# Token norm: VectorE pre-adds the squares of chunks k and k + 4, TensorE sums four chunks in place of eight

**Profiler page.** How to read it: one execution, slowest core, us unless ns; L and a number is a source line. 1 busy time by engine, 2 the same in 40 slices (tenths; PEclk the granted TensorE clock), 3 DMA queues, 4 the chain that set the end, 5 groups by cost and what they waited for, 6 DMA issues and landing times.

```text
span 1141.3 us, 18590 instructions; the slowest of 8 cores (1135.9 to 1141.3 us)
## 1 busy us (share of the span) xinstructions
PE 1087.8 (95%) x5854; PEld 529.7 (46%) x5854; DVE 580.8 (51%) x1005; ACT 544.8 (48%) x980; POOL 39.7 (3%) x56
## 2 busy tenths in 40 slices
PE   3899989989899999999999999999999999999998
PEld 1344446666543644444444444444444444444443
DVE  2467867676656644444444374525161607070706
ACT  3677778888789422222222346242515160606060
POOL 0000010000032000000000000000000000000000
PEclk9899999999999999999999999999999999999999
DMA  8935631341196762211120740040404040404007
GB/s 287 233 112 197 197 71 36 59 84 46 25 155 122 153 107 38 37 25 18 32 38 1 221 75 1 1 74 1 75 1 74 1 74 1 75 1 74 1 6 290
DMA packets 28140, 89.01 MB, mean 78 GB/s; under 512 B 2576, under 2 KB 14992, under 8 KB 21648
## 3 DMA queue, kind: packets, MB, share of 16 engines
q0 software_dynamic: 7072, 36.96, 18.9%
q1 hardware_dynamic: 20976, 50.86, 14.4%
HBM read 110.10 MB, written 12.58 MB: 107 GB/s over the span
## 4 chain that ended last, share of the span: by engine, by line
PE 83%; ACT 6%; issue 4%; DVE 4%; DMA 1%; ACTq 0%; SPq 0%; DVEq 0%
PE ps L782 19%; PE ps L770 19%; PE ps L706 15%; PE ps L747 5%; PE ps L720 5%; PE ps L517 4%; PE ps L717 2%; PE ps L543 2%; PE ps L487 2%; PE ps L480 2%; PE ps L556 2%; DVE arena L996 2%; DMA arena<-w_qkv 1%; ACT arena L904 1%; ACT arena L882 1%
## 5 line engine op out<-in xcount | busy, mean ns | idle before, releaser
L1205 DVE TENSOR_TENSOR arena<-ps,arena 128x512 f32<-128x512 f32 x256 | 176.7, 691 | 255.9 <-PE ps L782 223.2
L770 PE MATMUL ps<-arena 128*128 128x512 bf16 x1024 | 222.6, 379 | 0.0
L782 PE MATMUL ps<-arena 128*128 128x512 bf16 x1024 | 222.3, 379 | 0.0
L969 ACT ACTIVATE arena<-ps 128x512 f32<-128x512 f32 x128 | 76.4, 597 | 242.4 <-PE ps L770 241.9
L706 PE MATMUL ps<-arena 128*128 128x512 bf16 x768 | 181.4, 379 | 0.0
L770 PEld LDWEIGHTS ps<-arena 128*128 128x128 bf16 x1024 | 100.3, 98 | 120.8
L782 PEld LDWEIGHTS ps<-arena 128*128 128x128 bf16 x1024 | 100.1, 98 | 120.9
L935 ACT ACTIVATE arena<-ps,vec 128x512 f32<-128x512 f32 x96 | 66.1, 689 | 179.4 <-PE ps L706 179.4
L1170 DVE TENSOR_TENSOR arena<-arena,ps 128x512 f32<-128x512 f32 x96 | 66.0, 688 | 130.5 <-PE ps L720 94.2
L706 PEld LDWEIGHTS ps<-arena 128*128 128x128 bf16 x768 | 75.1, 98 | 90.3
L882 ACT ACTIVATE arena<-ps 128x512 bf16<-128x512 f32 (+1 forms) x184 | 86.1, 554 | 7.1 <-PE ps L543 6.6
(11 more groups left out here) (114 smaller groups left out, 958.6 us busy)
## 6 DMA issues: line engine op xcount, KB each, us to landing
arena<-xT SPq DMA_DIRECT2D x23, 1024.0 KB, 5.9
arena<-w_ff POOLq DMA_DIRECT2D x16, 1024.0 KB, 11.4
arena<-w_gate POOLq DMA_DIRECT2D x8, 1024.0 KB, 8.5
y<-arena SPq DMA_DIRECT2D x15, 512.0 KB, 4.2
arena<-w_qkv SPq DMA_DIRECT2D x6, 1024.0 KB, 14.7
xscratch<-arena SPq DMA_DIRECT2D x64, 64.0 KB, 2.1
arena<-xscratch SPq DMA_DIRECT2D x2, 2048.0 KB, 20.9
arena<-nabias POOLq DMA_DIRECT2D x4, 832.0 KB, 7.9
```

What stands on the lines that cost most here:

```text
L770: ins = e.matmul(ff_bank(g)[:], lhsT=w1s[s][:, k, fc * 128:(fc + 1) * 128], rhs=h2T[:, k, tb * 512:(tb + 1) * 512], start=(k == 0), stop=( ...
L782: ins = e.matmul(ff_bank(g)[:], lhsT=w2s[s][:, fc, d * 128:(d + 1) * 128], rhs=aTs[s][:, fc, tb * 512:(tb + 1) * 512], start=(fc == 0), st ...
L969: e.activation(out=t, in_=ff_bank(48 * grp + i)[:], func=AF.Relu).then_inc(a_rl, 1)
L1205: e.tensor_tensor(out=x1[tb][:, d, :], in0=ff_bank(g)[:], in1=x1[tb][:, d, :], op=ALU.add).then_inc(v_f2, 1)
```

**Timings so far.**

- time, median of 3 runs (lowest): 1138.89 us (1138.86 us)
- the profiled execution's own time: 1142.86 us
- span of its slowest core (core 5): 1141.3 us
- spans of the 8 cores: 1135.9 to 1141.3 us
- TensorE busy, of the span: 1087.8 us (95%)
- VectorE busy: 580.8 us (51%)
- ScalarE busy: 544.8 us (48%)
- the chain that ended last, by engine: TensorE 83%, ScalarE 6%, issue 4%, VectorE 4%

**Task.**

```python
def rmsnorm(x, g):
    xf = x.astype(jnp.float32)
    y = xf * lax.rsqrt(jnp.mean(xf * xf, axis=-1, keepdims=True) + EPS)
    return (y * g.astype(jnp.float32)).astype(x.dtype)

h = rmsnorm(x, norm1_g)            # (4, 4096, 1024)
z = h @ w_in                       # neighbourhood q/k/v | Fourier input | memory q | gates
mem_kv = rmsnorm(mem, mem_norm_g) @ w_mem_kv
# neighbourhood attention, Fourier mixing, memory attention, gated merge:
x = x + merged @ w_out
x = x + relu(rmsnorm(x, norm2_g) @ w_ff1)**2 @ w_ff2
```

**Change tried.** For blocks 3 to 16, once ScalarE has squared the block, VectorE adds the second half of `sq` (chunks 4 to 7) onto the first half (chunks 0 to 3), in place and in bf16. TensorE waits for this add (`v_sq`) instead of for the squares (`a_sq`), and runs 4 matmuls over the first half. Blocks 0 to 2 stay as they were. On VectorE the add stands one item ahead of the item after which TensorE sums the block.

```diff
+ADD_AFTER = {i - 1: n for i, n in SUMS_AFTER.items() if n >= 3}
+HALVED = 3
...
+        v_sq = sem("v_sq")
...
             def token_sums(n):
                 out = ps[7][:, (n % 2) * 256:(n % 2) * 256 + 256]
+                nk = 4 if n >= HALVED else 8
                 if n == 0:
                     e.wait_ge(a_sq, 1)
+                elif n < HALVED:
+                    e.wait_ge(a_sq, n + 2)
                 else:
-                    e.wait_ge(a_sq, n + 2)
+                    e.wait_ge(v_sq, n - HALVED + 1)
                 if n >= 1:
                     e.wait_ge(a_ln, n)
-                for k in range(8):
+                for k in range(nk):
...
-                    ins = e.matmul(out, lhsT=ones, rhs=sq[n % 2][:, k * 256:(k + 1) * 256], start=(k == 0), stop=(k == 7))
+                    ins = e.matmul(out, lhsT=ones, rhs=sq[n % 2][:, k * 256:(k + 1) * 256], start=(k == 0), stop=(k == nk - 1))
                 ins.then_inc(p_ss, 1)
...
+            def add_squares(n):
+                e.wait_ge(a_sq, n + 2)
+                e.tensor_tensor(out=sq[n % 2][:, 0:1024], in0=sq[n % 2][:, 0:1024], in1=sq[n % 2][:, 1024:2048], op=ALU.add).then_inc(v_sq, 1)
...
                 if i in CAST_AFTER:
                     cast_w(CAST_AFTER[i])
+                if i in ADD_AFTER:
+                    add_squares(ADD_AFTER[i])
```

**Effect.** The kernel now needs 1.5% more time.

The changed kernel took 1158.24 us (median of 4 runs, 1157.39 to 1158.91). Against the kernel before the ratio is 1.0152, with a 95% interval of 1.0116 to 1.0187: about 17 us slower by the ratio (19 us against the 1138.89 us of the table before). Runs in which the cores of a die took clearly longer at a lower clock than the rest are left out of all ratios and times from here on. The time is that of the slowest core; the span of the median core over these runs is 1154.7 us, against 1136.8 us in the runs of the kernel before that were taken beside the experiments, 17.9 us more.

A forecast was written before the change was run, and what follows sets the result against it. No engine alone was taken to set the pace: TensorE, ScalarE and VectorE hand items on in a ring. Losses of 2.5, about 1.7 and perhaps 0.5 us, given as about +4.5 us, made 1143 us (1137 to 1149 in 8 of 10 cases).

The forecast's parts named there:

- Removed matmuls, 0.43 us a block and 6.1 us of TensorE in all: Block sums on TensorE: dropping 4 of 8 matmuls in 14 blocks saves 0.43 us a block, 6.1 us in all.
- 9.7 us of VectorE work, mostly in idle time: On VectorE: 14 added adds of about 0.69 us each, 9.7 us in all, mostly in its idle time.
- The new wait in one block, 1.1 us: Block 10: VectorE's add ends at about 106.63 us, so TensorE starts its sums 1.1 us later than at 105.53.
- 0.25 us of loss a block for 10 blocks, and 0.7 us for two or three more: Loss from late sums: 2.5 us over 10 blocks, about 1.7 us over two or three where TensorE itself paced.
- 0.5 us more for a full VectorE between 120 and 140 us: VectorE, busy 18.28 of 20 us there, is filled by two or three more adds, costing perhaps 0.5 us more.
- The strongest rival of the prediction, 1132.8 us with TensorE pacing the stage: VectorE is early enough to hide the waits, TensorE paces, 6.1 us come off: 1132.8 us; no separate chance given.

**Why the prediction was wrong.**

The forecast was 1143 us (1137 to 1149), slower by 4.5 us; it became 1158.24 us, slower by about 17 us. The direction was right, and so was the mechanism in the main: TensorE waits for the add. The size of that wait over all blocks was far too small, and a fall of TensorE's clock was left out.

**The main cause of the measured loss** is that TensorE's block sums wait for the add, and the add stands late in VectorE's in-order list. TensorE waited 21.3 us for adds that it did not wait for before. With this wait alone (all eight matmuls, and a fill of 0.06 us in the add's place) the kernel was slower by a ratio of 1.0098, so 11 of the 17 us; with adds of 896 of the 1024 columns but no wait of TensorE for them it was not slower at all, 1.0000 (0.9984 to 1.0015); and with the adds moved to directly behind the scaling of the block before, all else as in the change, the ratio was 1.0014 (0.9986 to 1.0042). The rest of the loss comes with the add's own 0.68 us, which lengthens each such wait (21.3 us in place of 14.4), and with matmuls at the lower clock, 4.0 us on core 5; eight matmuls with a wait for the add took 1162.6 us, and with a wait for the fill 1152.57 us. How these 10 us divide between wait and clock is not shown. The halved sums give back some 4 us (1158.24 us).

**Removed matmuls, 0.43 us a block and 6.1 us of TensorE in all:** right as busy time (19.0 to 12.8 us), and rightly counted only against the wait, not as a gain of its own. With four matmuls and neither add nor wait (half of the squares left out) the ratio was 1.0001 (0.9974 to 1.0029): in the later blocks TensorE was done 0.43 us sooner in each round, and its idle time ahead of the next head sum grew from 0.36 to 0.79 us. In the earlier blocks a short stretch at a lower clock, which six of the eight cores don't have before, also took from the gain. TensorE's busy share of 95% says nothing about this. The Trainium skill, page "Perfetto Trace Analysis", section "Identifying the Most-Contended Engine", warns that matmul busy time is no good measure of how close a kernel is to its limit; this case agrees so far that TensorE was busy for 18.97 of the 20 us from 100 to 120 us before, and 56 fewer matmuls left the kernel's time where it was. The page's reason, that matmuls are pipelined, was not tested here.

**9.7 us of VectorE work, mostly in idle time:** right. It measured 9.5 us, and adds of 896 columns for which TensorE did not wait (8.6 us) cost nothing.

**The new wait in one block, 1.1 us:** 1.11 us in block 10, in part by luck. VectorE ended the scaling ahead of the add earlier relative to TensorE than in the kernel before (0.27 us behind it, not 0.41), and the 0.26 us between the end of the add and the start of the sums were not in the forecast.

**0.25 us of loss a block for 10 blocks, and 0.7 us for two or three more:** this is the step that failed. One block read from the steady part was taken for all. Block 10's wait is one of the shorter ones; the 13 waits sum to 21.3 us, 1.6 us each, and run to 3.13 us. The gaps between the blocks' sums grew by 8.8 us over blocks 3 to 11 on the median core (7.2 us on core 5), about 1 us a block. Even the two steady rounds from block 9's sums to block 11's grew from 14.2 to 15.5 us, 0.6 us a round and not 0.25. Where the waits are long in this early part, as the 2.53 us in block 3, VectorE itself waits for ScalarE (1.54 us) ahead of a scaling that stands in front of the add.

**0.5 us more for a full VectorE between 120 and 140 us:** the other step that failed, as large as the first. Over blocks 12 to 16 the loss was 8.7 us on the median core (10.1 us on core 5). A full VectorE was counted as time of its own, but its fullness was not the price: with adds of 896 columns and no wait of TensorE for them VectorE was busy for 19.27 of those 20 us and nothing was lost. The price was the queue ahead of the add. The folding of the Fourier weights (1.22 and 1.20 us for its two large parts) stands ahead of two of the adds, and TensorE waited for both, 2.32 and 3.13 us; the 8.7 us hold the lower clock behind these waits too. (These terms add up to 4.7 us, which the forecast gave as about 4.5.)

**Missing altogether, so put at nothing:** the clock. Before, the granted clock was 1.00 from 100 to 160 us. After, TensorE idled 2.32 us and then 3.13 us ahead of two blocks' sums, and the matmuls behind ran at the lower of its two levels (1.2 GHz of 2.4) for a while, with a granted clock of 0.50: 16 projection matmuls took 5.30 us, not 3.61, and 8 took 3.62 us, not 1.89. The Trainium skill, page "TensorE: Matmul & The Clock Gate", Part 1, says that the clock gate follows how busy the engine has lately been and knows a half rate and a full rate; the trace agrees in the two rates, with granted clocks of 0.50 and 1.00. The mean granted clock was 0.990 to 0.994 with the change, and 0.989 to 0.994 with such waits and eight matmuls, so the falls do not need the lighter sums. They do not go by the waits alone either: with a wait for fills only, 14.4 us in all, and eight matmuls the granted clock was 1.00 from 120 to 160 us on every core; with the adds one item earlier, 9.2 us of waits and four matmuls it fell there on all but one core. What decides a fall stays open.

**The strongest rival of the prediction, 1132.8 us with TensorE pacing the stage,** is refuted by the run with four matmuls, no add and no wait: it gained nothing (1139.8 us against 1140.2 us beside it). With the adds moved ahead the median core still took some 3.4 us more than before, and TensorE still waited 5.4 us for adds.

**What to carry to other kernels.**

When a step moves from an engine to another that works in order, the price can be set less by its duration than by the place where it stands in the new engine's list: look for what stands ahead of it there in every block, not in one. Put the step as early as its input and the list allow (here directly behind the scaling of the block before), and count an idle engine's free time as usable only at that place. Before taking work off an engine, look at its idle time inside one round: if it waits for another engine there, the work saved only lengthens that wait.

**What the runs showed of the hardware that was not expected.**

A wait need not cost its length alone. In the changed kernel two waits of 2.32 and 3.13 us were followed by stretches at half rate, so that 24 projection matmuls took 8.9 us (5.30 and 3.62) where the same counts took 5.5 us (3.61 and 1.89) elsewhere. The length of the wait does not tell: with the wait alone (a fill in the add's place, eight matmuls) TensorE idled 2.71 us ahead of block 14's sums, and the eight projection matmuls behind took 1.89 us, at the full rate. With eight matmuls and a wait for the add, a wait of 2.25 us had 16 matmuls at 5.30 us behind it, and one of 3.07 us had 8 at 1.89 us.
